# Conv shifts issued from two queues, with the second gate, three weight-remainder passes and two weight roundings moved, and a router with stationary tokens and earlier row gathering

## The chip, the cores and the metric

One NeuronCore of a Trainium2 chip runs the whole program. The metric is the device time of one execution in microseconds (us). An engine is called by the profile's names: PE (TensorE), DVE (VectorE), ACT (ScalarE), POOL (GpSimd), SP (SyncE, which only issues transfers here).

## The reference, cut to what matters

A two-layer encoder trunk on 256 tokens of width 1024, all in float32. Layer 0 is windowed attention and a dense SwiGLU with 3584 hidden units. Layer 1 is a convolution module followed by a mixture of 8 experts, of which each token takes two. The change lies in layer 1:

```
h = x @ pw1_w + pw1_b; a, g = split(h); h = a * sigmoid(g)
h = depthwise conv over tokens, 31 taps, per channel, + dw_b
h = silu(layer_norm(h)) @ pw2_w + pw2_b
x = layer_norm(alpha * x + h)
logits = x @ router                      (256 tokens x 8 experts)
top_v, top_i = top_k(logits, 2); gates = softmax(top_v)
y[t] = sum over the two experts of t of gate * swiglu_e(x[t])
x = layer_norm(alpha * x + y)
```

## The kernel before, in words

All weights are streamed from HBM as panels of 128 x 2048 floats (1 MB each), numbered through the whole program. SP loads a panel into one of 7 raw slots (`load`, L306), ACT rounds it to a first float32r part (`round_panel`, L505, written at L510), DVE computes the remainder (`rest_panel`, L705, written at L708), both into one of 3 split slots, and PE multiplies in three passes (`three_passes`, L1077 to L1081). A panel may be loaded once the remainder of the panel seven before it is made, and rounded once PE has used the panel three before it. Counters (semaphores) order all of this, and each engine follows a list written out by hand.

**Conv stage.** PE works through eight panels of pw1 (N_PW1 to N_PW1+7). They give value and gate channels; ACT makes the sigmoids (L647), DVE multiplies (`gated`, L931, written at L937): `gated(0)` gives channel tiles 0 to 3, `gated(1)` tiles 4 to 7. Tiles 0 and 1 are convolved on DVE (`convolve`, L941, 31 taps x 2 tiles, one instruction each at L948 and L952). Tiles 2 to 7 are convolved on PE (L1381). For that PE needs each tile in 16 shifted copies, made by 32-partition SBUF-to-SBUF transfers (L352): three "halves" of two tiles, 16 transfers each, all issued by SP in one row. The first half needs tiles 2 and 3, the second tiles 4 and 5, the third tiles 6 and 7. PE waits for a half before its two tiles (L1369 on), and before its fifth tile it takes a mean over the first three, for which ACT must have moved those out of PSUM (L654). A second mean over the other tiles releases the layer norm over channels on DVE (L975), and after it come variance, scale, swish and the four panels of pw2 (N_PW2 to N_PW2+3).

ACT rounds N_PW2 to N_PW2+2 ahead of its six conv moves. DVE makes the remainders of the same three after its last tap, ahead of L975. In `convolve`, `gated(1)` stands behind tap 17.

**Router.** x is transposed into `router_x`. PE multiplies the router (stationary, 8 columns) with all 256 tokens moving (L1417), DVE copies the 8 x 256 result (L1004), PE transposes it back (L1422), DVE copies it (L1006) and finds the two best experts. Counting matmuls (L1427 to L1431) give each token its slot in its expert. Then DVE builds for each expert a one-hot matrix (`one_hot`, L908, written at L913; two buffers), PE multiplies it with the row numbers (L1443, four matmuls an expert), and DVE turns the result into integers (`row_numbers`, L917, written at L920). POOL gathers the rows of the first expert by two indirect transfers (`fetch`, L472, issued at L479) into `x_slots`, one for each group of 128 slots. After the row sums of all eight experts PE waits for both transfers and transposes the first group (`transpose_rows`, L1319); ACT (L624) and DVE (L903) split it; then the loop over experts begins.

**Experts.** Each has 42 panels. One branch works on one tile of 128 slots, the other on two, where an expert has more than 128 tokens. The gather of the next expert is issued during the current one.

The line that the conv stage's transfers come from, and the row sums of the router:

```python
for j in range(SHIFTS):
    for k in range(SHIFTS):
        sp.dma_start(shifts[...], glu[QUAD * j:QUAD * j + QUAD, m:m + 2, k:k + SHIFT_LEN]
                     ).then_inc(shifts_in[half], 16)
```

Of the kernel before, what the change touches and what calls it, by code (L numbers as in the profile page):

```python
# [22 lines left out]
P = 128  # L23
D = 1024
T = 256
# [43 lines left out]
def build(nc, x, attn_w_qkv, attn_sink, attn_w_o, conv_pw1_w, conv_pw1_b, conv_dw_w, conv_dw_b,  # L69
# [14 lines left out]
    with ctx:  # L84
# [61 lines left out]

        h_silu = sb("h_silu", [P, TT, BANK])
# [8 lines left out]
        pick = sb("pick", [P, 2, TT, T])  # L156
        logitsT = sb("logitsT", [EXPERTS, T])
# [59 lines left out]
        logitsT_psum, logitsT_ready = sem("logitsT_psum"), sem("logitsT_ready")  # L217
# [6 lines left out]
        rows_in = sem("rows_in")  # L224
# [75 lines left out]

        block = ctx.enter_context(nc.Block())
# [3 lines left out]
        def _(sp):  # L305
# [39 lines left out]
            for half in range(3):  # L345
                m = PE_TILES[2 * half]
                sp.wait_ge(glu_done, m + 2)
                if half == 2:
                    sp.wait_ge(x_scaled, 3)
                for j in range(SHIFTS):  # L350
                    for k in range(SHIFTS):
                        sp.dma_start(shifts[QUAD * k:QUAD * k + QUAD, 2 * half:2 * half + 2, j, :],  # L352
                                     glu[QUAD * j:QUAD * j + QUAD, m:m + 2, k:k + SHIFT_LEN]
                                     ).then_inc(shifts_in[half], 16)
# [19 lines left out]
        def _(pool):  # L374
# [97 lines left out]
            def fetch(e):  # L472
# [5 lines left out]
                for st in range(TT):  # L478
                    pool.indirect_dma_start(x_slots[:, st, :], None, x_rows[:, :],  # L479
                                            bass.IndirectOffsetOnAxis(row_at[:, at, st, 0:1], 0),  # L480
                                            bounds_check=T - 1, oob_is_err=False).then_inc(rows_in, 16)
# [22 lines left out]
        def _(act):  # L504
# [145 lines left out]
            for i in range(3):  # L650
                round_panel(N_PW2 + i)
# [44 lines left out]
        def _(dve):  # L696
# [211 lines left out]
            def one_hot(e):  # L908

                if e >= 2:  # L910
                    dve.wait_ge(row_psum, e - 1)
                for tt in range(TT):
                    last = nc.vector.tensor_scalar(pick[:, e % 2, tt, :], consts[:, C_IOTA:C_IOTA + T],  # L913
# [3 lines left out]
            def row_numbers(e):  # L917

                dve.wait_ge(row_psum, e + 1)
                nc.vector.tensor_scalar(row_at[:, e, :, :].rearrange("p s k -> p (s k)"),  # L920
                                        bank(6 + e % 2, 0, 4), float(NO_ROW), None, ALU.add).then_inc(row_ready, 1)
# [43 lines left out]
            convolve(6, 18)  # L965
            gated(1)
            convolve(18, TAPS)
# [3 lines left out]
            for i in range(3):  # L971
                rest_panel(N_PW2 + i)
# [30 lines left out]
            dve.wait_ge(logitsT_psum, 1)  # L1003
            nc.vector.tensor_copy(logitsT[:, :], psum[0:EXPERTS, 0, 0:T]).then_inc(logitsT_ready, 1)  # L1004
# [41 lines left out]
            rest_gathered(0)  # L1046
            dve.wait_ge(routed, 1)
# [28 lines left out]
        def _(pe):  # L1076
# [147 lines left out]
            def swiglu(first, e, nt, q0, lhs):  # L1224
# [27 lines left out]
                if e is not None and nt == 2:  # L1252
                    transpose_rows(1, 2)[1].then_inc(xg2_psum, 1)
                def block(j, e):
# [31 lines left out]
                    if j:  # L1286
                        down(j - 1, 0, e)
                        if last_block:
# [3 lines left out]
                            pe.wait_ge(rows_in, number_of(32 * TT, 16 * TT, e))  # L1292
# [123 lines left out]
            for kt in range(KT):  # L1416
                last = nc.tensor.matmul(psum[0:EXPERTS, 0, 0:T], router[:, kt, :], router_x[:, kt, :],  # L1417
                                        start=kt == 0, stop=kt == KT - 1)
            last.then_inc(logitsT_psum, 1)
            pe.wait_ge(logitsT_ready, 1)  # L1420
# [83 lines left out]
```

## Time and profile before

| | us |
|---|---|
| three runs | 1693.61, 1698.64, 1699.59 (median 1698.64) |
| the profiled execution | 1697.24 |
| its span | 1695.4 |
| PE busy | 1577.8 (93%) |
| DVE busy | 1182.8 (70%) |
| ACT busy | 921.5 (54%) |
| POOL busy | 123.4 (7%) |

Times in the rows below are counted from the start of the span. The pw1 panels of the conv stage are done at about 437, the channel norm begins at 475.39, the pw2 panels at 485.92, the router at 517.58 and the first expert at 545.29. A row of a timeline is: start, duration, engine, line, operation, tiles, how many, and in brackets how long the engine had sat idle and for what. Matmuls are pipelined, so a group's duration ends with the last one's.

### The profile page before, as it was taken

The page shows a single profiled execution, that of the slowest core. Times are in us where ns is not written, and L with a number is a line of the kernel's source. Part 1 is how long each engine was busy: PE and PEld are TensorE (multiplying, and loading weights), DVE is VectorE, ACT ScalarE, POOL GpSimd, SP SyncE. Part 2 cuts the span into 40 slices and gives each one's busy share as a digit, 9 for nine tenths or more (in the row PEclk, how much of TensorE's full clock was granted, in tenths as well). Part 3 has the DMA queues.
Part 4 walks back from the last instruction along what each step waited for, and adds up shares of the span by engine and source line. Part 5 has one row for each costly group of instructions (what it writes and reads, how often), then busy time and mean ns, then how long its engine had stood idle before and what let it go on. Part 6 is the DMA issues. An engine that isn't in the chain of part 4 may idle for free.

```text
span 1695.4 us, 20024 instructions
## 1 busy us (share of the span) xinstructions
PE 1577.8 (93%) x7471; PEld 1271.0 (75%) x7472; DVE 1182.8 (70%) x912; ACT 921.5 (54%) x703; POOL 123.4 (7%) x104
## 2 busy tenths in 40 slices
PE   6789999988787999999997999999999999999993
PEld 5567888878565788888885787888887887887882
DVE  4675444467745888444443887888888888888886
ACT  3544343332232776433433776777777777777772
POOL 0103000004002000100000000001001001001000
PEclk9899999998896999999998999999999999999996
DMA  9336555543352999555554899999999999999991
GB/s 293 97 124 193 197 189 183 183 143 137 78 188 77 334 371 349 203 180 173 196 175 164 317 362 354 349 362 351 379 361 346 386 368 341 377 372 352 373 349 75
DMA packets 190534, 440.94 MB, mean 260 GB/s; under 512 B 11797, under 2 KB 15054, under 8 KB 190481
## 3 DMA queue, kind: packets, MB, share of 16 engines
q1 hardware_dynamic: 183552, 429.95, 71.4%
q0 software_dynamic: 6928, 10.24, 1.8%
q8 instruction: 39, 0.64, 0.2%
q14 instruction: 15, 0.11, 0.0%
HBM read 439.76 MB, written 10.49 MB: 266 GB/s over the span
## 4 chain that ended last, share of the span: by engine, by line
PE 87%; DVE 7%; ACT 2%; issue 1%; DMA 1%; SPq 1%; ACTq 0%; POOL 0%; DVEq 0%; POOLq 0%
PE psum L1079 27%; PE psum L1081 27%; PE psum L1080 27%; PE psum L1248 2%; DVE w_lo L708 2%; SPq L352 1%; ACT w_hi L510 1%; PE psum L1443 1%; DMA raw<-in_attn_w_qkv_dram 1%; DVE probs L754 1%; DVE row_max L759 1%; DVE cv L952 1%; PE psum L1319 1%; DVE stats L804 1%; DVE X L818 0%
## 5 line engine op out<-in xcount | busy, mean ns | idle before, releaser
L708 DVE TENSOR_TENSOR w_lo<-raw,w_hi 128x2048 fp32r<-128x2048 f32 x402 | 929.4, 2318 | 338.3 <-ACT w_hi L510 335.0
L510 ACT ACTIVATE w_hi<-raw 128x2048 fp32r<-128x2048 f32 x402 | 769.0, 1915 | 354.8 <-PE psum L1081 340.3
L1079 PE MATMUL psum<-w_hi,xg_hi 128*128 128x512 f32 x1008 | 406.2, 403 | 12.3 <-issue 10.8
L1081 PE MATMUL psum<-w_hi,xg_lo 128*128 128x512 f32 x1008 | 402.2, 399 | 0.0
L1080 PE MATMUL psum<-w_lo,xg_hi 128*128 128x512 f32 x1008 | 399.2, 396 | 1.1 <-issue 1.1
L1079 PE MATMUL psum<-w_hi,hT_hi 128*128 128x512 f32 x616 | 244.8, 397 | 4.8 <-DVE hT_lo L846 4.8
L1081 PE MATMUL psum<-w_hi,hT_lo 128*128 128x512 f32 x616 | 244.3, 397 | 0.0
L1080 PE MATMUL psum<-w_lo,hT_hi 128*128 128x512 f32 x616 | 243.7, 396 | 0.0
L1079 PEld LDWEIGHTS psum<-w_hi,xg_hi 128*128 128x128 f32 x1008 | 191.0, 189 | 60.9 <-issue 14.5
L1080 PEld LDWEIGHTS psum<-w_lo,xg_hi 128*128 128x128 f32 x1008 | 191.0, 190 | 46.7 <-issue 1.8
L1081 PEld LDWEIGHTS psum<-w_hi,xg_lo 128*128 128x128 f32 x1008 | 190.5, 189 | 46.1
L1079 PE MATMUL psum<-w_hi,xT_hi 128*128 128x512 f32 x336 | 134.6, 400 | 13.2 <-DVE w_lo L708 8.2
L1079 PEld LDWEIGHTS psum<-w_hi,hT_hi 128*128 128x128 f32 x616 | 116.0, 188 | 32.9 <-issue 2.7
L1080 PEld LDWEIGHTS psum<-w_lo,hT_hi 128*128 128x128 f32 x616 | 116.1, 188 | 28.2
L1081 PEld LDWEIGHTS psum<-w_hi,hT_lo 128*128 128x128 f32 x616 | 116.1, 188 | 28.1
L1080 PE MATMUL psum<-w_lo,xT_hi 128*128 128x512 f32 x336 | 133.1, 396 | 0.0
L1081 PE MATMUL psum<-w_hi,xT_lo 128*128 128x512 f32 x336 | 132.9, 396 | 0.0
L577 ACT ACTIVATE hT_hi<-psum 128x512 fp32r<-128x512 f32 (+1 forms) x63 | 43.7, 694 | 134.6 <-PE psum L1248 134.6
L487 POOL DMA_INDIRECT y_rows<-ye,row_at x16 | 25.1, 1570 | 1042.8 <-DVE ye L896 1040.4
L598 ACT ACTIVATE h_silu<-psum 128x512 f32<-128x512 f32 (+1 forms) x63 | 43.7, 694 | 87.7 <-PE psum L1081 87.7
L846 DVE TENSOR_TENSOR hT_lo<-psum,hT_hi 128x512 fp32r<-128x512 f32 (+1 forms) x63 | 50.6, 803 | 50.9 <-ACT hT_hi L577 50.9
L1079 PEld LDWEIGHTS psum<-w_hi,xT_hi 128*128 128x128 f32 x336 | 64.6, 192 | 27.9 <-issue 8.6
(175 smaller groups left out, 1004.5 us busy)
## 6 DMA issues: line engine op xcount, KB each, us to landing
raw<-in_moe_w_gate_dram SPq DMA_DIRECT2D x114, 1024.0 KB, 5.6
raw<-in_moe_w_up_dram SPq DMA_DIRECT2D x112, 1024.0 KB, 5.6
raw<-in_moe_w_down_dram SPq DMA_DIRECT2D x112, 1024.0 KB, 5.1
raw<-in_ffn_w_gate_dram SPq DMA_DIRECT2D x14, 1024.0 KB, 5.3
raw<-in_ffn_w_up_dram SPq DMA_DIRECT2D x14, 1024.0 KB, 5.0
raw<-in_ffn_w_down_dram SPq DMA_DIRECT2D x14, 1024.0 KB, 4.9
raw<-in_conv_pw_w_dram SPq DMA_DIRECT2D x12, 1024.0 KB, 5.0
raw<-in_attn_w_qkv_dram SPq DMA_DIRECT2D x6, 1024.0 KB, 15.3
```

The costliest lines, as they stand in the source:

```text
L352: sp.dma_start(shifts[QUAD * k:QUAD * k + QUAD, 2 * half:2 * half + 2, j, :], glu[QUAD * j:QUAD * j + QUAD, m:m + 2, k:k + SHIFT_LEN]).the ...
L487: pool.indirect_dma_start(y_rows[:, :], bass.IndirectOffsetOnAxis(row_at[:, e, st, 1:2], 0), ye[:, st, :], None, bounds_check=2 * T - 1, o ...
L510: nc.scalar.activation(w_hi[:, n0 % SPLIT, :], raw[:, n0 % RAW, :], ACT.Copy).then_inc(hi_ready, 1)
L577: nc.scalar.activation(hT_hi[:, t0:t0 + nt].rearrange("p t k n -> p t (k n)"), psum[:, 2:2 + nt, :], ACT.Copy).then_inc(hT_hi_ready, 1)
L598: nc.scalar.activation(h_silu[:, 0:nt, :], psum[:, 0:nt, :], ACT.Silu).then_inc(silu_done, 1)
L708: nc.vector.tensor_tensor(w_lo[:, n0 % SPLIT, :], raw[:, n0 % RAW, :], w_hi[:, n0 % SPLIT, :].bitcast(fp32), ALU.subtract).then_inc(lo_rea ...
L754: nc.vector.scalar_tensor_tensor(probs[:, k, 2 * b:2 * b + 2, :].rearrange("p q t -> p (q t)"), bank(2 * (s % 2) + b), HD ** -0.5, mask[:, ...
L846: nc.vector.tensor_tensor(flat(hT_lo), psum[:, 2:2 + nt, :], flat(hT_hi).bitcast(fp32), ALU.subtract).then_inc(hT_lo_ready, 1)
L1079: nc.tensor.matmul(o, st[0], mv[0], start=start, stop=False)
L1080: nc.tensor.matmul(o, st[0], mv[1], start=False, stop=False)
L1081: return nc.tensor.matmul(o, st[1], mv[0], start=False, stop=stop)
L1248: last = nc.tensor.transpose(bank(ub[tt], kk * P, kk * P + P), h[:, tt, kk * P:kk * P + P], ident)
```

## The change

Conv stage: the 16 transfers of the second and of the third half are divided, copies with j = 0 and 1 on SP and j = 2 and 3 on ACT. ACT rounds N_PW2 ahead of its 16 transfers, and N_PW2+1 and N_PW2+2 behind them. `gated(1)` moves from behind tap 17 to behind tap 12. DVE's remainder of N_PW2+1 moves behind the second quarter of the pw2 input, that of N_PW2+2 behind the fourth.

Router: the tokens become the stationary side (two tiles of 128, eight steps each) and the 8 router columns move, so that the logits come out with tokens on partitions; the copy and the transposes back are gone. The one-hot matrices of all experts have their own place. DVE makes the row numbers of the first expert as soon as its sums are there, those of the other seven in one instruction behind `rest_gathered(0)`. PE does the row sums of experts 0 to 3, then waits for the first group of gathered rows alone and transposes it, then does the sums of experts 4 to 7. The gather has a counter for each group.

```diff
+        pick = sb("pick", [P, EXPERTS, TT, T], where=router_scope)
...
-        pick = sb("pick", [P, 2, TT, T])
-        logitsT = sb("logitsT", [EXPERTS, T])
...
-        rows_in = sem("rows_in")
+        rows_in = [sem(f"rows_in{st}") for st in range(TT)]
...
+        def shift(queue, half, j):
+            m = PE_TILES[2 * half]
+            for k in range(SHIFTS):
+                queue.dma_start(shifts[QUAD * k:QUAD * k + QUAD, 2 * half:2 * half + 2, j, :],
+                                glu[QUAD * j:QUAD * j + QUAD, m:m + 2, k:k + SHIFT_LEN]
+                                ).then_inc(shifts_in[half], 16)
...
             for half in range(3):
-                m = PE_TILES[2 * half]
-                sp.wait_ge(glu_done, m + 2)
+                sp.wait_ge(glu_done, PE_TILES[2 * half] + 2)
                 if half == 2:
                     sp.wait_ge(x_scaled, 3)
-                for j in range(SHIFTS):
-                    for k in range(SHIFTS):
-                        sp.dma_start(...).then_inc(shifts_in[half], 16)
+                for j in range(SHIFTS if half == 0 else 2):
+                    shift(sp, half, j)
...
                 for st in range(TT):
+                    if e:
+                        pool.wait_ge(rows_in[st], 16 * e)
                     pool.indirect_dma_start(x_slots[:, st, :], None, x_rows[:, :],
...
-            for i in range(3):
+            round_panel(N_PW2)
+            for half in (1, 2):
+                act.wait_ge(glu_done, PE_TILES[2 * half] + 2)
+                if half == 2:
+                    act.wait_ge(x_scaled, 3)
+                for j in (2, 3):
+                    shift(act, half, j)
+            for i in (1, 2):
                 round_panel(N_PW2 + i)
...
             def one_hot(e):
-                if e >= 2:
-                    dve.wait_ge(row_psum, e - 1)
...
-            def row_numbers(e):
-                dve.wait_ge(row_psum, e + 1)
-                nc.vector.tensor_scalar(row_at[:, e, :, :]..., bank(6 + e % 2, 0, 4), float(NO_ROW), ...
+            def row_numbers(first, n):
+                nc.vector.tensor_scalar(row_at[:, first:first + n, :, :]...,
+                                        bank(7 if first == 0 else 6, 0, 4 * n), float(NO_ROW), None,
+                                        ALU.add).then_inc(row_ready, n)
...
-            convolve(6, 18)
+            convolve(6, 13)
             gated(1)
-            convolve(18, TAPS)
+            convolve(13, TAPS)
...
-            for i in range(3):
-                rest_panel(N_PW2 + i)
+            rest_panel(N_PW2)
...
                                         ALU.subtract).then_inc(z_lo, 1)
+                if i == 1:
+                    rest_panel(N_PW2 + 1)
+            rest_panel(N_PW2 + 2)
             rest_panel(N_PW2 + 3)
...
-            dve.wait_ge(logitsT_psum, 1)
-            nc.vector.tensor_copy(logitsT[:, :], psum[0:EXPERTS, 0, 0:T]).then_inc(logitsT_ready, 1)
             dve.wait_ge(logits_psum, 1)
...
-            row_numbers(0)
+            dve.wait_ge(row_psum, 1)
+            row_numbers(0, 1)
             for e in range(2, EXPERTS):
                 one_hot(e)
-                row_numbers(e - 1)
-            row_numbers(EXPERTS - 1)
...
             rest_gathered(0)
+            dve.wait_ge(row_psum, EXPERTS)
+            row_numbers(1, EXPERTS - 1)
...
-            for kt in range(KT):
-                last = nc.tensor.matmul(psum[0:EXPERTS, 0, 0:T], router[:, kt, :], router_x[:, kt, :], ...)
-            last.then_inc(logitsT_psum, 1)
-            pe.wait_ge(logitsT_ready, 1)
             for tt in range(TT):
-                last = nc.tensor.transpose(bank(1, ...), logitsT[:, tt * P:tt * P + P], ...)
+                for kt in range(KT):
+                    last = nc.tensor.matmul(bank(1, tt * EXPERTS, (tt + 1) * EXPERTS),
+                                            router_x[:, kt, tt * P:tt * P + P], router[:, kt, :],
+                                            start=kt == 0, stop=kt == KT - 1)
...
-            for e in range(EXPERTS):
+            def row_sums(e):
                 pe.wait_ge(pick_ready, e + 1)
...
-            pe.wait_ge(rows_in, 16 * TT)
+            for e in range(4):
+                row_sums(e)
+            pe.wait_ge(rows_in[0], 16)
             for last in transpose_rows(0, 0):
                 last.then_inc(xg_psum, 1)
+            for e in range(4, EXPERTS):
+                row_sums(e)
```

Inside the expert loop PE waits for `rows_in[0]` ahead of the first group's transposes and, in the two-tile branch, for `rows_in[1]` ahead of the second group's.

## Rows read from the trace of the kernel before

**Rows 1.** The page, part 4: shares of the chain by engine.
```profile
PE 87%; DVE 7%; ACT 2%; issue 1%; DMA 1%; SPq 1%; ACTq 0%; POOL 0%; DVEq 0%; POOLq 0%
```

**Rows 2.** Stretches: length, busy time (instructions) by engine, PE clock, DMA share, GB/s.
```profile
450.00:452.00 2.00, 0.00 (x0) 0.00 (x0) 2.00 (x6) 0.00 (x0) 0.00 (x0) 0.50 0.51 117
468.00:470.00 2.00, 2.00 (x44) 1.17 (x36) 0.00 (x0) 0.39 (x1) 0.00 (x0) 1.00 1.05 399
517.50:523.20 5.70, 5.61 (x16) 1.77 (x16) 2.13 (x1) 0.71 (x1) 3.93 (x5) 0.64 0.87 286
528.90:542.70 13.80, 13.78 (x65) 13.80 (x66) 4.84 (x21) 1.74 (x1) 2.14 (x2) 0.50 0.02 3
1300.00:1420.00 120.00, 119.82 (x532) 96.24 (x532) 103.80 (x59) 87.45 (x59) 7.56 (x5) 1.00 1.00 365
```

**Rows 3.** The chain of waits through the conv stage: start, duration, what.
```profile
462.31 2.04 DMA shifted<-glu
...
464.39 1.56 PE psum L1367 x6
465.96 7.04 PE psum L1381 x128
...
475.39 0.70 DVE cv L975
```

**Rows 4.** Line 352, the last two halves of the shift transfers.
```profile
L352 SPq DMA_DIRECT2D shifted<-glu x32: 585/597/1440, 441.6 to 462.3; - x32
```

**Rows 5.** Timeline of PE: conv tiles 2, 3 and 4.
```profile
437.34 7.11 PE L1381 MATMUL psum<-shifted,tap_mats 128*32 128x256 f32 x128
453.26 0.66 PE L1381 MATMUL psum<-shifted,tap_mats 128*32 128x256 f32 x4 [8.81 <-DMA shifted<-glu]
```

**Rows 6.** Timeline of DVE around the second gate.
```profile
431.19 9.58 DVE L952 SCALAR_TENSOR_TENSOR cv<-glu,taps,cv 128x256 f32<-128x256 f32 x24
440.70 1.65 DVE L937 SCALAR_TENSOR_TENSOR glu<-psum,conv_cols,cv 128x256 f32<-128x256 f32 x4
442.27 12.59 DVE L952 SCALAR_TENSOR_TENSOR cv<-glu,taps,cv 128x256 f32<-128x256 f32 x26
```

**Rows 7.** Timeline of ACT: roundings and the first conv move.
```profile
427.02 3.73 ACT L510 ACTIVATE w_hi<-raw 128x2048 fp32r<-128x2048 f32 x2
...
437.50 1.92 ACT L510 ACTIVATE w_hi<-raw 128x2048 fp32r<-128x2048 f32 x1 [4.19 <-PE psum L1081]
441.07 0.48 ACT L654 ACTIVATE cv<-psum,conv_cols 128x256 f32<-128x256 f32 x1 [1.64 <-PE psum L1381]
```

**Rows 8.** Timeline of DVE: second quarter of the pw2 input, next remainder.
```profile
486.82 0.69 DVE L990 TENSOR_TENSOR xT_lo<-shifted,xT_hi 128x512 fp32r<-128x512 f32 x1 [0.95 <-ACT xT_hi L667]
...
496.06 2.29 DVE L708 TENSOR_TENSOR w_lo<-raw,w_hi 128x2048 fp32r<-128x2048 f32 x1 [5.26 <-ACT w_hi L510]
```

**Rows 9.** Timeline of PE through the router.
```profile
517.58 5.61 PE L1417 MATMUL psum<-router_x,router 128*8 128x256 f32 x16 [0.88 <-DVE router_x L998]
...
526.22 0.39 PE L1427 MATMUL psum<-chosen,consts 128*128 128x8 f32 x2 [2.23 <-DVE row_of L1025]
...
528.92 13.79 PE L1443 MATMUL psum<-row_of,pick 128*128 128x2 f32 x64 [1.42 <-DVE pick L913]
542.57 1.95 PE L1319 MATMUL psum<-consts,x_slots 128*128 128x128 f32 x8
545.29 0.79 PE L1079 MATMUL psum<-w_hi,xg_hi 128*128 128x512 f32 x1 [0.77 <-DVE xg_lo L903]
```

**Rows 10.** Timeline of DVE through the router.
```profile
524.02 0.17 DVE L1006 COPY logits<-psum 128x16 f32<-128x16 f32 x1 [0.38 <-PE psum L1422]
...
527.62 0.24 DVE L1029 SCALAR_TENSOR_TENSOR slot<-psum,chosen 128x8 f32<-128x8 f32 x2 [1.38 <-PE psum L1431]
```

**Rows 11.** Line 479, the first gather: its row, and its landing.
```profile
L479 POOL DMA_INDIRECT x_slots<-x_rows,row_at x1: 1113/1113/1113, 531.9 to 531.9; - x1
...
DMA to landing us min/median/max: 3.4/3.4/3.4
```

More of the change, by code:

```diff
@@ L145, in build @@
         conv.close()
+        router_scope = ExitStack()
+        pick = sb("pick", [P, EXPERTS, TT, T], where=router_scope)
+        router_scope.close()
         h_silu = sb("h_silu", [P, TT, BANK])
@@ L908, in one_hot @@
             def one_hot(e):
-                if e >= 2:
-                    dve.wait_ge(row_psum, e - 1)
                 for tt in range(TT):
-                    last = nc.vector.tensor_scalar(pick[:, e % 2, tt, :], consts[:, C_IOTA:C_IOTA + T],
+                    last = nc.vector.tensor_scalar(pick[:, e, tt, :], consts[:, C_IOTA:C_IOTA + T],
                                                    slot[:, tt, e:e + 1], None, ALU.is_equal)
                 last.then_inc(pick_ready, 1)
-            def row_numbers(e):
-                dve.wait_ge(row_psum, e + 1)
-                nc.vector.tensor_scalar(row_at[:, e, :, :].rearrange("p s k -> p (s k)"),
-                                        bank(6 + e % 2, 0, 4), float(NO_ROW), None, ALU.add).then_inc(row_ready, 1)
+            def row_numbers(first, n):
+                nc.vector.tensor_scalar(row_at[:, first:first + n, :, :].rearrange("p e s k -> p (e s k)"),
+                                        bank(7 if first == 0 else 6, 0, 4 * n), float(NO_ROW), None,
+                                        ALU.add).then_inc(row_ready, n)
             swiglu(N_FFN, None, TT, 0)
@@ L1252, in swiglu @@
                 if e is not None and nt == 2:
+                    pe.wait_ge(rows_in[1], number_of(16, 16, e))
                     transpose_rows(1, 2)[1].then_inc(xg2_psum, 1)
@@ L1415, in _ @@
             pe.wait_ge(rx_dve, 2)
-            for kt in range(KT):
-                last = nc.tensor.matmul(psum[0:EXPERTS, 0, 0:T], router[:, kt, :], router_x[:, kt, :],
-                                        start=kt == 0, stop=kt == KT - 1)
-            last.then_inc(logitsT_psum, 1)
-            pe.wait_ge(logitsT_ready, 1)
             for tt in range(TT):
-                last = nc.tensor.transpose(bank(1, tt * EXPERTS, (tt + 1) * EXPERTS), logitsT[:, tt * P:tt * P + P],
-                                           ident[0:EXPERTS, 0:EXPERTS])
+                for kt in range(KT):
+                    last = nc.tensor.matmul(bank(1, tt * EXPERTS, (tt + 1) * EXPERTS),
+                                            router_x[:, kt, tt * P:tt * P + P], router[:, kt, :],
+                                            start=kt == 0, stop=kt == KT - 1)
             last.then_inc(logits_psum, 1)
@@ L1441, in _ @@
                     for tt in range(TT):
-                        at = 2 * st
-                        last = nc.tensor.matmul(bank(6 + e % 2, at, at + 2), pick[:, e % 2, tt, st * P:st * P + P],
+                        at = 2 * st if e == 0 else 4 * (e - 1) + 2 * st
+                        last = nc.tensor.matmul(bank(6 if e else 7, at, at + 2), pick[:, e, tt, st * P:st * P + P],
                                                 row_of[:, tt, e, :], start=tt == 0, stop=tt == 1)
                 last.then_inc(row_psum, 1)
-            pe.wait_ge(rows_in, 16 * TT)
+            for e in range(4):
+                row_sums(e)
+            pe.wait_ge(rows_in[0], 16)
             for last in transpose_rows(0, 0):
                 last.then_inc(xg_psum, 1)
+            for e in range(4, EXPERTS):
+                row_sums(e)
             with pe.Fori(0, EXPERTS) as e:
```

8 lines of the change are left out of this document (2 added, 6 removed).

## Prediction

> **What bounds the kernel now.** I read the chain of waits by engine first: 87% of what ended last is PE [rows 1]. Then the table by stretches. In a stretch of one-tile experts PE is busy 119.82 of 120 us [rows 2]. So a microsecond by which the first expert starts earlier should reach the end whole, and one by which it starts later as well. What lies ahead of the experts is a string of single links, and there I read the chain in order of time. In the conv stage it runs through SP's 32 transfer issues, then the last landing, the first mean, two conv tiles and the layer norm of channels [rows 3]. PE shows that from the other side: it ends its first two conv tiles at 437.34 + 7.11 = 444.45 and stands until the second half of the copies is there, at 453.26 [rows 5]. The 32 issues start 441.6 to 462.3, one each (462.3 - 441.6) / 31 = 0.668 us, though one lasts 0.6 [rows 4]. The transfer engines are busy only 0.51 of the time meanwhile, against 1.05 when weights load at full rate [rows 2], so it is the issuing that limits, not the moving.
>
> In the router PE never stands long, but it is slow: the row sums take 13.79 us for 64 matmuls of 2 columns, 0.215 each, at a granted clock of 0.50, which is 1.2 GHz [rows 2, 9].
>
> **Conv stage, part by part.** *Gate.* The first PE conv matmul starts at 437.34 and ACT is released by the last pw1 panel at 437.50 [rows 5, 7]. DVE, with taps at 9.58 / 24 = 0.40 each from 431.19 [rows 6], would be through the 14 taps that are left ahead of the gate at 436.8. So `gated(1)` starts with PE's release, near 437.5, not at 440.70: 3.2 earlier. SP's first issue of the second half moves from 441.6 to 438.4.
>
> *Second half.* Eight issues on each queue. If ACT issues as SP does (the assumption of the sum), the last of eight starts at 438.4 + 7 x 0.668 = 443.1 and lands 2.04 later [rows 3], at 445.1, against 453.26: PE's conv tiles go on 8.1 earlier. PE then has stood for under 1 us and should keep its clock, so the two tiles take 7.1 [rows 5] and end at 452.2.
>
> *Third half and what is queued behind ACT's issues.* SP's and ACT's eight more are issued by 438.4 + 16 x 0.668 = 449.1 and landed by 451, hidden behind PE's tiles. But ACT now stands in its issues for 10.7 us, and behind them are two weight roundings, 3.73 us [rows 7], and three moves of conv tiles of 0.48 [rows 7], for which PE's first mean waits: 449.1 + 3.7 + 1.5 = 454.3. So not the copies but ACT releases the mean, at 454.3 against 464.39 [rows 3]: **10.1 us** earlier. All after it, up to the pw2 panels, is the same work.
>
> *What is hidden.* DVE's 36 later taps start near 439.1 and take 14.4 (at 0.40) to 17.4 (at 12.59 / 26 = 0.48 [rows 6]), the one remainder after them about 2.3: over by 459, and the channel norm needs DVE at 475.4 - 10.1 = 465.3. Cost 0; without that cover it would be the lateness itself. The remainder of N_PW2+1 now stands behind the second quarter, 487.5 to 489.8 in the old times [rows 8], and PE comes to that panel only when it is through the first, when ACT is released at about 494.1 (496.06 less a rounding of 1.9) [rows 7, 8]. That of N_PW2+2 ends near 493.5, with one more panel of PE ahead of it. Both cost 0, with 4 us of cover. SP is through its transfers 14 us earlier, so four expert panels can load earlier, and the two that wait for the moved remainders load later, both long ahead of the first expert. Three of them may run beside ACT's last issues; the third half has 451 against 454.3 in hand.
>
> The price of an issue on ACT is not in the trace. Bounds: 0.6 (SP's own row), giving a release at 453.2, 11.2 earlier; and twice 0.668, the two queues taking turns, giving no gain and no loss, since 438.4 + 21.4 + 5.2 = 465.0. I take 0.668, because the transfer engines at 0.51 have room for just one more such stream. On this the Trainium skill speaks against the change, in its page "DMA: Bandwidth & Descriptors", section "Issuing engines are not separate DMA queues": several issuing engines share the same 16 transfer engines, and save only sequencer time, "which is usually small relative to the DMA itself". By that rule most of the 10.1 us would be missing; it is the second rival.
>
> **Router, part by part.** *Logits.* Removed: from 517.58 to the copy at 524.02, 6.44 us of matmul, copy, transpose [rows 9, 10]. In its place 16 matmuls as 32 records, with 128 stationary columns and 8 moving. The nearest row is the row sums, 128 stationary and 2 moving: 0.215 each, so 32 x 0.215 = 6.9 plus 0.15 to the copy, **0.6 slower**. Bounds: the ten counting records cost 1.40 with their end [rows 9, 10], which is 0.11 each at the high clock: 3.5 in all, 2.8 faster. I take 0.215, because in 13.79 us of the nearest matmuls the clock stayed at 0.50 [rows 2].
>
> *Counting.* Today the clock rises to 2.4 GHz in the last part of the old router matmuls (0.64 on average [rows 2]), and the counting matmuls profit. If it stays at 1.2, they cost 10 x 0.215 + 0.3 = 2.4 against 1.40: **1.0 slower**. Bounds 0 and 1.0.
>
> *Row numbers.* The first gather is asked for at the same point of the sequence as before: issued 531.9, landed 3.4 later at 535.3 [rows 11]. Four experts' sums end at 528.92 + 6.9 = 535.8, so PE need not stand for the rows, with 0.5 in hand. PE's own work is the same, 13.79 + 1.95 [rows 9]. What goes is the 0.77 in which it waits for the split of the first group [rows 9], now beside the last four sums: **0.8 faster**; between 0.3 slower (rows 1 us later) and 1.9 faster (a code-fetch gap of about a microsecond at the loop's entry hidden too). One-hot matrices without waits and one late row-number instruction lie beside PE: 0. POOL's new waits are on gathers of the expert before, landed some 120 us ago: 0.
>
> **Sum:** -10.1 + 0.6 + 1.0 - 0.8 = -9.3 us. Against the profiled execution's own time 1697.24 that is 1687.9, its span 1686.1. The median of the three runs is 1.4 above it, so against the median the forecast is 1689.3.
>
> **The rivals.** *1. The clock also rises in the new router:* 32 x 0.11 and no dearer counting, -2.8 in place of +1.6, total -13.7: 1684.9. Against it is the flat 0.50 of the row sums. Chance 0.10.
>
> *2. The moving limits, not the issuing:* 32 copies still need 0.668 each, whoever issues them. Only the gate's 3.2 us stays at the second half (450.1); the third half lands at about 461.1, ACT is free long before if its issues are not held up, and the mean comes 3.3 earlier. With +0.8 of the router: 1696.1. For it speaks that two streams at 0.51 sum to 1.02, all there is; against it, that 1.05 at 399 GB/s is reached with weights. This is what the skill's sentence would come to here. Chance 0.15.
>
> *3. ACT issues dearer and holds up its own moves; the kernel is slower.* Release is 438.4 + 16a + 5.2, with a the price of an issue on ACT. It equals the old 464.39 at a = 1.30; with the router's +0.8 the kernel is slower from a = 1.25 on. At a = 1.44, the longest issue of SP [rows 4], the release is at 466.6, the total +3.0: 1701.6. For it: ACT is in line with everything that waits; against it: the median is 0.597. Chance 0.08.
>
> *4. The issues overlap only in part,* a about 0.9: release 458.0, total -5.6, 1693.0. Chance 0.15.
>
> My own case has 0.52. About 0.5%, 8.5 us, is what a measurement of this kernel can tell from no change. My case lies 0.8 us beyond that line, and the three runs alone are 6 us apart, so it gives 0.35 to faster and 0.17 to same. With rival 1 and a little of rival 4 that is 0.47 faster; same 0.50; slower by over 8.5 us would need a = 1.78 or a new code-fetch gap, 0.03. The range runs from rival 1 with a microsecond of scatter, 1684, to rival 2, 1696.5.
>
> **What the profile after would show.** The second gate at about 437.5. Sixteen issues on ACT at 0.6 to 0.7 each, the share of the transfer engines near 1.0 meanwhile. PE's third conv tile at 445; its first mean waiting for ACT's moves near 454, not for a transfer; the channel norm at 465.3. The router's matmuls at 0.215 with a clock of 0.50, and the counting ones as slow. The first group's transposes after the fourth sum without a wait. The first expert at 545.29 - 9.3 = 536.0. The forecast is wrong if an issue on ACT costs 0.9 or more, if the copies land later than eight issues explain, or if the new router runs at 0.11 a matmul.

## The result, and the profile after

The changed kernel takes 1683.26 us, the median of four runs (1682.58 to 1683.40). Four runs of the kernel before gave 1697.24 (1693.61 to 1699.59). The ratio is 0.9921, 95% interval 0.9908 to 0.9934: 13.98 us less where 9.3 were forecast, and 0.74 us below the forecast's range. The profiled execution took 1683.21 with a span of 1681.4, against 1697.24 and 1695.4.

PE's timeline after, conv tiles and first mean (start, duration, engine, line, what, how many, the idle time before and its releaser):

```profile
437.71 7.11 PE L1394 MATMUL psum<-shifted,tap_mats 128*32 128x256 f32 x128
446.10 7.11 PE L1394 MATMUL psum<-shifted,tap_mats 128*32 128x256 f32 x128 [1.28 <-DMA shifted<-glu]
455.35 1.53 PE L1380 MATMUL psum<-cv,mean_w 128*128 128x256 f32 x6 [2.14 <-ACT cv L667]
457.75 7.11 PE L1394 MATMUL psum<-shifted,tap_mats 128*32 128x256 f32 x128 [0.86 <-POOL tap_mats L447]
```

Against [rows 3, 5] the third conv tile starts 7.16 earlier, the first mean 9.04 and the fifth tile (465.96 before) 8.21. The stage begins 0.37 later than before, a scatter of the executions, so the three steps gain 7.5, 9.4 and 8.6. The releasers are others as well: the first mean now waits for ACT, and the fifth tile for POOL, which no row of before showed.

ACT's timeline after (the first row is its 16 transfer issues), and the rows of line 305, which issues all shifted copies (duration of an issue minimum, median and maximum in ns, then first and last start):

```profile
438.73 12.31 ACTq L305 DMA_DIRECT2D shifted<-glu  x16
451.14 3.71 ACT L516 ACTIVATE w_hi<-raw 128x2048 fp32r<-128x2048 f32 x2 [20.01 <-issue]
454.75 1.55 ACT L667 ACTIVATE cv<-psum,conv_cols 128x256 f32<-128x256 f32 x4
```

```profile
L305 SPq DMA_DIRECT2D shifted<-glu x32: 586/597/2259, 416.1 to 450.1; - x32
L305 ACTq DMA_DIRECT2D shifted<-glu x16: 592/632/1937, 438.7 to 450.4; - x16
```

ACT spends 12.31 / 16 = 0.77 us on an issue, not 0.668, but not evenly. Its first 13 issues take 8.75 us, 0.673 each. Then one lasts 1.94 and the next 0.88, and at the same time SP's queue stands in its longest issue, 2.26. Its roundings and moves stand behind in one row without a gap. A stretch of the stage (length, busy time and instructions of PE, PE's weight loads, DVE, ACT and POOL, PE clock, DMA share, GB/s) shows the transfer engines far fuller than the 0.51 at 117 GB/s of [rows 2]:

```profile
440.00:446.00 6.00, 4.82 (x92) 2.62 (x84) 6.00 (x16) 0.00 (x0) 4.52 (x1) 1.00 0.84 220
```

The timelines of DVE and POOL after:

```profile
437.82 1.66 DVE L948 SCALAR_TENSOR_TENSOR glu<-psum,conv_cols,cv 128x256 f32<-128x256 f32 x4 [0.63 <-PE psum L1093]
439.39 14.33 DVE L963 SCALAR_TENSOR_TENSOR cv<-glu,taps,cv 128x256 f32<-128x256 f32 x36
...
467.25 2.48 DVE L985 TENSOR_TENSOR cv<-cv,psum 128x512 f32<-128x512 f32 x4 [11.33 <-PE psum L1380]
```

```profile
441.48 18.08 POOL L447 TENSOR_TENSOR tap_mats<-consts,taps 128x1024 f32<-128x1024 f32 x2 [40.67 <-PE psum L1394]
```

POOL builds the tap matrices (L447) of the fifth and sixth conv tile. Before, it did so in 1.91 and 2.09 us, one soon after the other. These are its rows of before:

```profile
441.11 1.91 POOL L443 TENSOR_TENSOR tap_mats<-consts,taps 128x1024 f32<-128x1024 f32 x1 [40.54 <-PE psum L1381]
444.56 2.09 POOL L443 TENSOR_TENSOR tap_mats<-consts,taps 128x1024 f32<-128x1024 f32 x1 [1.54 <-PE psum L1381]
```

Now the pair takes 18.08 and ends at 459.56; it starts beside an unbroken row of DVE's taps, and its first instruction ends only behind that row and the remainder after it. PE's fifth tile waits 0.86 us for the first of them.

The router after, PE's timeline:

```profile
508.75 6.96 PE L1431 MATMUL psum<-router,router_x 128*128 128x8 f32 x32 [0.88 <-DVE router_x L1011]
517.94 0.59 PE L1437 MATMUL psum<-chosen,consts 128*128 128x8 f32 x2 [2.23 <-DVE row_of L1036]
...
521.66 6.96 PE L1454 MATMUL psum<-row_of,pick 128*128 128x2 f32 x32 [1.42 <-DVE pick L924]
528.48 1.95 PE L1332 MATMUL psum<-consts,x_slots 128*128 128x128 f32 x8
530.22 6.83 PE L1454 MATMUL psum<-row_of,pick 128*128 128x2 f32 x32
538.32 0.79 PE L1091 MATMUL psum<-w_hi,xg_hi 128*128 128x512 f32 x1 [1.27 <-issue]
```

The 32 records are 16 float32 matmuls in two passes each, and a pass of the new router costs 6.96 / 32 = 0.215, as in the row sums. The transposes of the gathered rows start without a wait, in the middle of the sums. The 0.77 us ahead of the first expert [rows 9] is gone, and in its place stands a wait of 1.27 whose releaser is "issue": nothing that the profile shows.

The first expert starts 6.97 us earlier, yet the span is 14.0 shorter. The rest came inside the experts. The chain of waits gives the transposes that open the fourth and the fifth expert, and the last ones, which stand near the end of the eighth expert for a ninth that does not exist (start, duration), before and after:

```profile
1041.77 0.87 PE psum L1319 x8
...
1167.96 0.87 PE psum L1319 x8
...
1657.05 0.87 PE psum L1319 x8
```

```profile
1032.04 0.87 PE psum L1332 x8
...
1154.20 0.87 PE psum L1332 x8
...
1642.97 0.87 PE psum L1332 x8
```

From the first expert's matmuls to the last of these it is 1657.05 - 545.29 = 1111.76 before and 1642.97 - 538.32 = 1104.65 after: 7.1 less, of an expert loop in which the change alters only waits for gathered rows. By expert the 7.1 are 2.0 in the first (in part because its gap, 1.13 before, now stands ahead of its first matmul), 0.8 in the third, 4.0 in the fourth (126.19 to 122.16) and 0.3 in the others. The chain of before shows what stood in the fourth:

```profile
1050.23 2.30 DVE w_lo L708
1052.53 1.06 issue
1053.59 0.49 PE psum L1079
1054.08 0.28 PE psum L1080
1054.36 0.43 PE psum L1081
```

The remainder that PE needs is made at 1052.53, and PE starts only 1.06 later. It had idled for 2.54 us in all, and its matmuls then take 0.43 each, against 0.24 at full clock. The stretch around it (columns as above) had a clock of 0.84 on average:

```profile
1050.00:1056.00 6.00, 3.46 (x12) 2.46 (x11) 4.42 (x3) 2.70 (x3) 1.77 (x2) 0.84 0.99 361
```

So behind the gap PE ran at 1.2 GHz for a while, which is why the gap costs about 4 and not 2.5. PE's waits of before list three such gaps in the experts, with 1.13 near 548.5, 8.26 near 927 and this one; after, two remain, 1.27 at the start and 7.39 near 917:

```profile
PE psum L1079 <- issue: 10.8, 2, 8.3
...
PE psum L1080 <- issue: 1.1, 1, 1.1
```

```profile
PE psum L1091 <- issue: 8.7, 2, 7.4
```

And the page's row of the instruction queue (packets, MB, share) is smaller, 39 packets before, 34 after:

```profile
q8 instruction: 39, 0.64, 0.2%
```

```profile
q8 instruction: 34, 0.56, 0.1%
```

So the theory to test was: an idle gap without a releaser is PE fetching code in its loop, and its size depends on where the loop's code lies. The new router has 14 matmuls with 14 weight loads more than the old one (28 instructions of PE ahead of the loop). The rival: the experts gain by the time at which they start, or by what the conv stage does.

### The profile page after: what moved, and what is told of

It reads as the page before. It is cut to its first block, busy times and chain, and to the rows that moved or that the text cites. A ratio compares the mean times of both kernels' runs of the same rounds, so it can differ in the third digit from the quotient of the medians.

```text
span 1681.4 us, 20048 instructions
## 1 busy us (share of the span) xinstructions
PE 1576.1 (94%) x7485; PEld 1275.8 (76%) x7486; DVE 1179.2 (70%) x905; ACT 920.8 (55%) x703; POOL 137.5 (8%) x104
## 4 chain that ended last, share of the span: by engine, by line
PE 88%; DVE 6%; ACT 1%; issue 1%; POOL 1%; DMA 1%; ACTq 0%; SPq 0%; DVEq 0%; POOLq 0%
PE psum L1091 28%; PE psum L1093 27%; PE psum L1092 27%; PE psum L1260 2%; DVE w_lo L721 2%; POOL tap_mats L447 1%; ACT w_hi L516 1%; PE psum L1454 1%; DMA raw<-in_attn_w_qkv_dram 1%; PE psum L1394 1%; PE psum L1332 1%; DVE probs L767 1%; DVE row_max L772 1%; DVE stats L817 1%; DVE X L831 0%
```

## The experiments

All are compared with the kernel before on the same chips; its median was 1696.17 (17 runs) beside e1 to e4, 1697.78 (13) beside e5 to e8, and 1696.50 (23) beside e9 to e12. "Experts" is the time from the first expert's matmuls to the last transposes, in the one profiled execution of each version. The last column counts the PE instructions that a version has ahead of the loop beyond the kernel before; one float32 matmul is four, two passes with a weight load each. The rows stand in the order of the argument.

| | median (n) | ratio, 95% | first expert | experts | fourth expert | PE |
|---|---|---|---|---|---|---|
| before | 1697.24 (4) | | 545.29 | 1111.8 | 126.2 | 0 |
| after | 1683.26 (4) | 0.9908 to 0.9934 | 538.32 | 1104.7 | 122.2 | 28 |
| e1 conv part | 1685.43 (4) | 0.9916 to 0.9949 | 534.93 | 1110.2 | 126.3 | 0 |
| e2 router part | 1693.95 (10) | 0.9975 to 0.9994 | 546.65 | 1105.9 | 122.3 | 28 |
| e3 7 matmuls | 1691.43 (8) | 0.9961 to 0.9983 | 547.22 | 1104.2 | 122.3 | 28 |
| e9 2 matmuls | 1698.20 (10) | 1.0002 to 1.0022 | 549.59 | 1108.5 | 126.2 | 8 |
| e10 14 matmuls | 1690.83 (8) | 0.9957 to 0.9979 | 547.00 | 1106.2 | 122.2 | 56 |
| e12 28 waits | 1694.63 (10) | 0.9981 to 1.0000 | 545.33 | 1106.7 | 122.3 | 14 |
| e11 conv part, 7 matmuls | 1681.78 (4) | 0.9905 to 0.9938 | 537.29 | 1103.9 | 122.2 | 28 |

**The conv part alone** is the kernel before with the conv half of the diff, its router untouched.

> The kernel before with the conv part of the change alone (two queues, gate, moved roundings and remainders); router as before. The changed kernel had its channel norm 8.1 us earlier, the router 8.8 us earlier. Theory 'place': the 7 us gained inside the experts come from where PE's code for the expert loop lies, and that is as before here. So the first expert starts some 8.8 us earlier, the stretch of the fourth expert (between the first-group transposes at 1041.77 and 1167.96 before) stays at 126, and the time is 8 to 9 us lower. Rival 'time': the gaps depend on when the loop is entered; then the fourth expert takes 122 here too and the time is 12 to 13 us lower.

1685.43 us, ratio 0.9932 (0.9916 to 0.9949). The stage began at 436.43 here. From there it is 98.50 to the first expert, where before it is 545.29 - 437.34 = 107.95: the conv part is worth **9.45**. The first mean comes 9.9 earlier, the fifth tile, held up 1.36 by POOL, 8.6. The fourth expert kept its 126.3, with a gap of 2.67 on "issue", so its gain did not come with the conv part. The experts took 1110.2, 1.5 less than before, most of it a shorter wait in the third. The median is 10.7 below that of before, more than the 8 to 9 expected.

**The router part alone.**

> The kernel before with the router part alone; conv stage as before. By the changed kernel's rows the router itself costs about 1.9 us more up to the first expert's start. Theory 'place': the fourth expert takes 122 in place of 126 and the first expert 2 us less, the second boundary 1 us less, so the time is 5 us lower than before although the router is slower. Rival 'time': nothing is gained inside the experts, and the time is 1 to 2 us higher.

1693.95 us, ratio 0.9985 (0.9975 to 0.9994). From the stage's begin to the first expert 109.73, that is **1.8 slower**, and the experts 5.9 shorter, the fourth 122.3. A router that is slower by itself makes the kernel faster.

**Seven useless matmuls.** The kernel before, and in the idle time ahead of the third conv tile seven matmuls of two columns, into a part of PSUM that is unused then; nothing else.

```diff
             for t in range(len(PE_TILES)):
+                if t == 2:
+                    for _ in range(7):
+                        nc.tensor.matmul(bank(6, 0, 2), ident, ident[:, 0:2], start=True, stop=True)
```

> The kernel before with seven extra matmuls of two columns (28 PE instructions, as many as the new router adds) while PE stands for the second half of the shifted copies, whose result is overwritten. Theory 'place': the fourth expert takes 122 in place of 126, perhaps the first one less as well, time 3 to 7 us lower. Rival 'order': the gaps go because PE enters the loop behind row sums and not behind a wait; then the fourth expert stays at 126 and the time is that of before within 1 us.

1691.43 us, ratio 0.9972 (0.9961 to 0.9983): added work that helps nobody takes about 5 us off. The fourth expert took 122.3 and the experts 1104.2, with no wait named "issue" left. Near 925 PE still waits, but for a remainder, 6.94 us; so of the 8.26 there before only about 1.3 was the gap.

**Two, and fourteen of them.** Same place, other counts.

> The kernel before with only two two-column matmuls added on PE between the second and third conv tile (8 instructions of PE ahead of the expert loop, in a place where PE idles). Theory of the place (the pause for code between experts 3 and 4 depends on where the loop's code lies): 8 instructions move the loop little, so either the pause of 2.5 us and the stretch at 1.2 GHz behind it remain and the time is the one of before (-1 to +1), or it is already gone and the time falls by 5 to 7 as with 28 instructions; nothing between. Rival (the padding matmuls help by what they do to PE ahead of the third tile, its clock say): the saving goes by their number, -1 to -2 here, and lies in the conv stage.

> The kernel before with fourteen two-column matmuls added in the same idle place (56 instructions). Theory of the place: the fourth expert takes 122.2 as with 28 instructions unless the pause has moved to another point of the loop; the stretch from the first expert's matmuls to the last transposes is 1104 to 1106, or back at 1110 to 1112, and nothing of it is proportional to the number. Rival (what the matmuls do to PE): twice the saving of seven, -11, within the conv stage.

With two: 1698.20, 0.1% slower, its interval just above no change. The fourth expert's gap is there as before (2.52 us, 126.2 in all), and that at the loop's entry, 1.13 just behind the first matmuls before, now stands ahead of the first one with 3.71 (so it lies outside the experts' 1108.5):

```profile
549.59 0.79 PE L1079 MATMUL psum<-w_hi,xg_hi 128*128 128x512 f32 x1 [3.71 <-issue]
```

With fourteen: 1690.83, as with seven. Eight instructions make it slightly worse, 28 and 56 better by about the same amount. The saving does not go with their number, and it lies in the experts, not in the conv stage, which speaks for the place and against a help by their work. My "nothing between" for two matmuls missed that a gap can also grow.

**Instructions without work.** To separate the place from what matmuls do to PE, 28 waits on a semaphore that has long reached its value, in the same idle place.

```diff
+                if t == 2:
+                    for _ in range(28):
+                        pe.wait_ge(sig_done, 8)
```

> The kernel before with 28 satisfied waits of PE's queue on a semaphore that stands at its value long before, in the same idle place, and no matmul: as many instructions as seven matmuls, none of them work. Theory of the place: the same as with seven matmuls, fourth expert 122.2 to 122.4 instead of 126.2, time -5 to -7. Rival (what the matmuls do to PE, not their place in the code): no change, fourth expert 126.2.

The expectation took the 28 waits for as many instructions as seven matmuls. They are half as many, since one instruction carries two of the waits. The page of the profile counts 20038 instructions here against 20024 before, 14 more; with seven matmuls it counts 20052, 28 more.

```profile
span 1690.4 us, 20038 instructions
```

The timeline of PE in this kernel, and a stretch of it, which for the same time before reads 3.46 us busy of 6.00 at a clock of 0.84:

```profile
1055.70 0.50 PE L1079 MATMUL psum<-w_hi,xg_hi 128*128 128x512 f32 x1 [0.18 <-DVE w_lo L708]
```

```profile
1050.00:1056.00 6.00, 5.82 (x25) 4.42 (x24) 4.65 (x4) 4.72 (x4) 2.89 (x2) 1.00 1.05 403
```

The gap of 2.54 is 0.18, the clock stays at 1.00, the entry's 1.13 is gone, and the instruction queue has its 34 packets. The first expert starts at 545.33, within 0.04 of before, so the start time is not the cause. The experts take 5.1 less, and the span is 5.0 shorter. The median says less, 1694.63, 0 to 0.2% faster, with runs from 1691.66 to 1697.61. So instructions ahead of the loop that do no work take the fourth expert's gap away. The fourth expert is the same in every profile: 125.9 to 126.3 in the four kernels with 0 or 8 instructions more (before, e1, e8, e9), 122.2 to 122.3 in the ten with 14, 28 or 56. The medians are less even: e2, e3, e10 and e12 lie 2 to 6 us below the kernel before. Part of the spread between their profiled executions lies in the third expert, 144.5 us in e3 and 146.8 in e10 and e12, where PE waits 6.94, 8.48 and 8.58 near 925. Whether that goes with the version or with the execution is open, since each has one profile.

**Both gains together.** The conv part and the seven matmuls.

> The kernel before with the change's conv part and seven two-column matmuls on PE in the idle time ahead of the third tile. Theory (conv part -8.5 to -9.5, place -6, the two adding up; the router part brings nothing but its instructions): first expert near 535 to 536, stretch to the last transposes 1104 to 1106, time 1680 to 1682, that is 1 to 3 below the whole change. Rival (the experts' gain hangs on the time at which the loop starts): the conv part with padding stays at 1684 to 1686 like the conv part alone.

1681.78 us, ratio 0.9921 (0.9905 to 0.9938). Here the first expert starts at 537.29 and the experts take 1103.9. The conv part and the added instructions add up, and give the whole change's time without its router.

**The gate alone.** The gate and the remainders moved, all 48 transfers on SP: the conv part without the second queue.

```diff
-            convolve(6, 18)
+            convolve(6, 13)
             gated(1)
-            convolve(18, TAPS)
+            convolve(13, TAPS)
```

> The kernel before with the second gate moved ahead and the remainders of N_PW2+1 and N_PW2+2 moved behind, all transfers still on SP alone. Theory: issuing limits and the gate gives its own share: second half landed 3.2 earlier, channel norm 3.2 earlier, time 3 us lower, PE's expert code in the same place and its fourth expert at 126. The other 6 us of the conv stage are then the second queue's. Rival: POOL, shut out by the longer row of taps, gives its tap matrix only at about 457.5 to 460, which is still ahead of the fifth tile and costs nothing; if it does decide, the norm gains less than 3.

1694.06 us, ratio 0.9980 (0.9969 to 0.9990). PE:

```profile
437.84 7.11 PE L1383 MATMUL psum<-shifted,tap_mats 128*32 128x256 f32 x128
450.53 8.96 PE L1383 MATMUL psum<-shifted,tap_mats 128*32 128x256 f32 x128 [5.58 <-DMA shifted<-glu]
461.48 1.56 PE L1369 MATMUL psum<-cv,mean_w 128*128 128x256 f32 x6 [1.98 <-DMA shifted<-glu]
```

Counted from the stage's begin, the third tile comes 3.2 earlier, as the gate does, and the first mean 3.4. With the second queue (e1) they come 7.5 and 9.9 earlier. So the gate brings 3.4 of the mean's gain and the second queue 6.5. The fourth expert took 125.9, as expected of a kernel with no instruction more. POOL, with all transfers on SP:

```profile
441.61 18.08 POOL L443 TENSOR_TENSOR tap_mats<-consts,taps 128x1024 f32<-128x1024 f32 x2 [40.84 <-PE psum L1383]
```

It is as slow here as in the changed kernel, so the second queue is not what slows it. It costs nothing yet, since PE's fifth tile comes later.

**Room for POOL.** The whole change, and DVE pauses in its taps until each of the two tap matrices is built.

```diff
-            convolve(13, TAPS)
+            convolve(13, 17)
+            dve.wait_ge(tap_mat_ready, TAP_RING + 1)
+            convolve(17, 26)
+            dve.wait_ge(tap_mat_ready, TAP_RING + 2)
+            convolve(26, TAPS)
```

> The changed kernel with two waits in DVE's taps (before taps 17 and 26) for POOL's fifth and sixth tap matrix. In the changed kernel POOL's fifth tap matrix took from 441.5 to 457.7, in the kernel before 1.9. Theory 'shut out': POOL's two-input multiply gets no turn while DVE's taps, which read two tensors from SBUF, follow each other without a pause. Then the matrix takes about 2 us here, PE goes on with its fifth conv tile straight behind the first mean, at about 456.9 in place of 457.75, and the time is 0.5 to 1 us lower. Rival: POOL is slow for another reason (its operands lie under the transfers of the shifted copies); then the waits make DVE late, and the channel norm comes later than 467.25.

1683.50 us, ratio 0.9935 (0.9914 to 0.9955). POOL:

```profile
440.39 2.93 POOL L447 TENSOR_TENSOR tap_mats<-consts,taps 128x1024 f32<-128x1024 f32 x1 [40.53 <-PE psum L1398]
443.84 2.16 POOL L447 TENSOR_TENSOR tap_mats<-consts,taps 128x1024 f32<-128x1024 f32 x1 [0.53 <-PE psum L1398]
```

The pair takes 5.6 instead of 18.08, PE's fifth tile starts without a wait, and the channel norm comes 28.3 after the stage's begin, against 29.5. The transfers run beside it as in the changed kernel (a DMA share of 0.87 from 440 to 446, against 0.84), so they are not what slows POOL; the row of DVE's taps is. The 1.2 us does not show in the median, which lies within the scatter.

But an unbroken row of taps does not always keep POOL out. Its second instruction starts at 443.84, half a microsecond after the taps went on at 443.35, and takes 2.16. In the kernel before the second one also ran inside a row of taps, from 444.56 to 446.65 [rows 6], and there a tap was the one that waited, 2.12 us in place of 0.47:

```profile
L952 DVE SCALAR_TENSOR_TENSOR cv<-glu,taps,cv x5: 468/471/2123, 443.6 to 446.9; 128x256 f32<-128x256 f32 x5
```

Which of the two engines gets in is not settled by these runs.

**ACT's order.** The same, and ACT makes its first three conv moves ahead of the two roundings.

```diff
-            for i in (1, 2):
-                round_panel(N_PW2 + i)
             for t, m in enumerate(PE_TILES):
+                if t == 3:
+                    for i in (1, 2):
+                        round_panel(N_PW2 + i)
```

> The changed kernel with DVE's two waits for the tap matrices, and with ACT's first three conv moves ahead of its two weight roundings in place of behind them. Theory: the roundings, 3.7 us, are what PE's first mean waits for. The mean should start as soon as PE is through its fourth conv tile, 1.8 us earlier than with the waits alone, and the channel norm 3 to 4 us earlier than in the changed kernel. Rival: the third half of the copies then decides and gives only a part of it.

1681.43 us, ratio 0.9915 (0.9896 to 0.9933). PE's first mean no longer waits:

```profile
446.15 7.11 PE L1399 MATMUL psum<-shifted,tap_mats 128*32 128x256 f32 x128 [1.30 <-DMA shifted<-glu]
453.19 1.56 PE L1385 MATMUL psum<-cv,mean_w 128*128 128x256 f32 x6
454.68 7.11 PE L1399 MATMUL psum<-shifted,tap_mats 128*32 128x256 f32 x128
```

The channel norm is 464.19 - 437.73 = 26.5 behind the stage's begin, where the change has 29.5 and the kernel before 38.1.

**The old logits back.** The whole change with the old way to the logits, and seven useless matmuls so that the loop's code lies about where it did.

> The changed kernel with the logits computed as before (router stationary, tokens moving, copy and transposes back), and seven extra two-column matmuls in PE's wait for the last layer norm, which keep PE's number of instructions ahead of the expert loop. Theory: stationary tokens cost 0.6 for the logits and 1.0 for the counting matmuls at the low clock. From the start of the logits to the slots it should be 10.0 us here against 11.6 in the changed kernel, and the time about 1.6 lower. Rival: the counting matmuls are as slow here as well, because the clock had fallen for another reason; then 0.6 or nothing.

1683.17 us, ratio 0.9920 (0.9901 to 0.9938). Router matmuls to the row sums took 11.01 us, the new router 12.91, the old 11.34 [rows 9]: 1.9 better, and yet the time of the whole is the changed kernel's. In the profiled execution the third expert gave the 1.9 back, 146.9 us against 145.0.

**All of it.** ACT's order, POOL's room, the old logits and the padding.

> All three edits on the changed kernel: DVE's waits for the tap matrices, ACT's moves ahead of its roundings, and the old logits with seven extra matmuls. Theory: the gains lie in a row on the same chain and add up: 1.2 + 1.8 + 1.6 = 4.6 us below the changed kernel, about 1679, if the expert loop keeps its place. Rival: the order of the roundings delays a pw2 panel and gives part of it back.

1680.82 us (1675.94 to 1681.20), ratio 0.9898 (0.9877 to 0.9919), the lowest median of all, though its interval overlaps those of e5 and e6. What it has over the change lies in the conv stage. From router to row sums it took 12.74, since the clock did not rise in the old router this time:

```profile
506.02 6.00 PE L1442 MATMUL psum<-router_x,router 128*8 128x256 f32 x16 [0.87 <-DVE router_x L1018]
...
515.04 0.59 PE L1452 MATMUL psum<-chosen,consts 128*128 128x8 f32 x2 [2.23 <-DVE row_of L1045]
```

The same router code took 5.28 in e5.

## Why the prediction was wrong

**The failed step** is that the sum has no term for the expert loop. The prediction says that a microsecond by which the first expert starts earlier "should reach the end whole", and adds up only what lies ahead of the experts. What came earlier did reach the end. But the loop itself became 7.1 us shorter, 4.0 of it in the fourth expert. Without that the time would have been near 1690, close to the 1689.3 forecast and inside the range.

The profile of before had the rows to doubt it, PE's waits on "issue" of 2.54, 1.13 and 8.26 us in the loop (of the last only about 1.3 was a gap), and the prediction spoke of a code-fetch gap only at the loop's entry and only as worth about a microsecond, or as a new one that makes the kernel slower. The 28 instructions more were in the diff, and their price, with its sign open, was missing from the sum and from the range. Experiments e2, e3, e10 and e12 show each by itself that the fourth expert's gap goes when instructions are put ahead of the loop, and e9 that it stays with eight.

How it comes about is open: no trace here shows PE waiting for a fetch. The Trainium skill, "Runtime: NRT & Kernel Launch", section "Instruction fetch mechanics", says that a taken branch whose target lies outside the current window of two pages stalls for the fetch. The fewer packets of the instruction queue agree with that, 34 against 39.

**The conv term**, 10.1, was 8.5 at the channel norm (475.39 to 467.25, and the 0.37 of the stage's begin) and 9.2 at the router (517.58 to 508.75). The 0.7 between the two is a clock that came back earlier behind PE's wait: the first 10.53 us of the pw2 panels were granted 0.76 before and 0.83 after, both with PE busy throughout (the stretch before, then after, columns as above):

```profile
485.92:496.45 10.53, 10.53 (x36) 8.48 (x37) 2.46 (x4) 5.98 (x9) 0.00 (x0) 0.76 0.00 0
```

```profile
477.78:488.31 10.53, 10.53 (x39) 8.57 (x40) 7.39 (x6) 5.99 (x9) 0.00 (x0) 0.83 0.48 148
```

Most of its steps came as told: the gate started with PE's release (437.82, 0.1 behind PE's first tile), the mean waited for ACT and not for a copy, DVE's moved remainders cost nothing. The third tile's wait was 1.3, where the prediction had under 1. Two sizes were off. Sixteen issues on ACT took 12.31, not 10.7: 1.6 later at the rounding. The price of 0.668 held for the first 13; the rest is the one issue of 1.94, in which both queues stood, and why they did stays open. The mean gave some of it back, since it begins behind the first of the three moves, not behind all: forecast at 454.3, it began at 455.35 in a stage that began 0.37 late. And POOL was missing. The prediction counted DVE's row of taps as hidden, which it was for DVE, but POOL did not get in beside that row, and PE waited 0.86 us for it. In [rows 6] the gate had broken the row just where POOL's first instruction began; its second got in without a break. The Trainium skill, "GPSIMD Engine Reference", section "1. Specifications", names contention of the two engines at SBUF when a vector instruction has two SBUF inputs, and the taps are such. The trace agrees that they contend: POOL's pair took 18.08 us beside the taps and 5.6 with the pauses, and where POOL got in, a tap took 2.12.

**The router terms** were right but for one: +0.6 for the logits (508.75 to the copy at 515.75 is 7.00 against 6.44), +1.0 for the counting (rows of 0.57), no wait for the gathered rows. The last one, -0.8, was wrong: the wait of 0.77 went and one of 1.27 with no releaser came, so the term was +0.3, as large as its worse bound but for another reason than late rows. So the first expert came 7.3 earlier net of the stage's begin, not 9.3, and 7.3 + 7.1 - 0.4 is the 14.0 of the span.

**The rivals.** The clock did not rise in the new router, whose passes took 0.215 to the end, so the first is out; that its 1684.9 is the nearest of the times given is luck. The second, the moving as the limit, is out: the copies of both queues moved 220 GB/s where SP's alone moved 117. The sentence of the Trainium skill that the prediction quotes, from "DMA: Bandwidth & Descriptors", section "Issuing engines are not separate DMA queues", says that issuing on several engines saves only sequencer time, "which is usually small relative to the DMA itself". For these copies it was not small, with 0.67 us an issue and a landing 2.0 behind it: that time was the bound, and the second queue brought the mean 6.5 us of it, by e8 against e1. The mean issue of 0.77 lies between my own case and the fourth rival's 0.9. The third, at 1.25 and more, is out.

## What to carry to other kernels

When PE's waits in a loop include gaps with no releaser, as here, ask whether they depend on how many instructions stand ahead of the loop: count those that an edit adds, give the change a range of as many microseconds as those gaps hold, in both directions, and run the kernel before with as many harmless instructions as a control. Take their number from the profile, not from the source. When issues move to a second engine, look at that engine's own queue behind them, and move what others wait for ahead of what nobody waits for. When a row of two-input vector instructions changes, look at what POOL does beside it.

## What the runs showed of the hardware

Small SBUF-to-SBUF transfers cost the issuing queue 0.67 us each on SP and, for the first 13, on ACT, and two queues do issue side by side (220 GB/s against 117). In the traces of before, after, e1, e4 and e11 each issuing queue also stood in one issue of 1.4 to 2.3 us.

Instructions that do nothing, put ahead of a loop, took a gap of 2.5 us out of it and 4 us off its fourth pass: 14, 28 and 56 of them did, 8 did not. In the profiled execution 14 took 5.1 us off the whole loop, in the median 1.9; 8 cost 0.1% of the kernel.

Two instructions of POOL of 2 us each took 18.08 together beside unbroken vector instructions with two inputs from SBUF. In the kernel before one of them got in beside such a row, and a tap took 2.12 in place of 0.47.

The same 16 passes of router matmuls took 5.14 to 6.00 us between versions, at a mean granted clock of 0.70 to 0.60 (e1 and e7).
